# State input stored in 8 KB rows and read back in 1 KB rows, heavy weight pieces issued by SyncE in order of free slots, first chunk evicted three units later

## The chip, the cores and the metric

The kernel runs on all 8 cores of one Trainium2 chip, each core on an eighth of the queries. The time is that of one launch in device microseconds, set by the slowest core. Nothing is exchanged between the cores; every core reads the same weights for itself.

## What is computed

One decoder layer on 512 positions of width 2048, all in fp32: RMS norm, one projection to q, k, v, the state input u (1024 columns) and two gates; dilated window attention in 12 heads; an S5 state space branch on u (64 groups of 16 channels, 64 complex states each); the merge of both through sigmoid gates, an output projection, and a SwiGLU block of width 5632.

```python
h = rms_norm(x, norm_mix_pre)
q, k, v, u, gate_a, gate_s = split(h @ w_in)
y = gelu(s5_ssm(u, ...))                       # u: every position, 1024 channels
merged = sigmoid(gate_a) * attn_branch + sigmoid(gate_s) * (y @ w_glu_v) * sigmoid(y @ w_glu_g)
x = x + rms_norm(merged @ w_out, norm_mix_post)
return x + rms_norm((silu(h2 @ w_ffn_gate) * (h2 @ w_ffn_up)) @ w_ffn_down, norm_ffn_post)
```

## The kernel before, in words

**Weights.** They are cut into pieces of 1 MB (128 partitions of 8 KB). An own piece ("p", m) serves only the 64 positions of this core: `own_piece` (line 682) multiplies it in 8 matmuls of 512 columns. Four of them make one chunk of 512 output columns. The state input u is needed for all 512 positions and at more than fp32r precision, so its weights are 8 heavy pieces ("h", 0) to ("h", 7), buffer `raw<-wh`. Each is split into a high and a low part, ScalarE first (`split_hi`, line 933), then VectorE (`split_lo`, line 1176, written over the raw piece), and TensorE multiplies it in four quarters of 12 matmuls (lines 610 to 633).

**Order.** `unit_order` writes the order of TensorE's work out: quarters ("q", h, k) with own pieces between them, then key states and key scores ("g", "s"), token sums ("x"), and from there own pieces only. s counts the units, and every engine walks the same list and does its share of each step at a fixed s. Within the heavy quarters own piece 2 is unit 12, own pieces 19 and 37 are units 39 and 65. `hop(x)` builds the state tables and multiplies them with u, from unit 39 on.

**Loads.** SyncE (SP) issues the list LOADS in order and waits before each load until its slot is free (`slot_is_free`, line 505 for a slot whose last piece was used). In the heavy quarters the own pieces have four slots, and one or two more. Two slots hold heavy pieces. Heavy pieces 0 and 1 are in LOADS; 2 to 7 are issued by ScalarE on its own queue (`load_heavy`, line 1029), behind `split_hi(h, 3)` in its program, a point at which the piece two back has been used up. The first own pieces go into the slots of the inputs x.

**The path of u.** `heavy_results(c)` (line 1203) multiplies the sums in PSUM by the row factors `rstd_b` into `u_st`, once behind four column tiles and twice behind two (U_HEAVY). ScalarE stores each tile in a DMA of its own (`store_u`, line 1020): 8 DMAs of 128 rows of 2 KB to the DRAM tensor `u_d`. SP reads it back (`load_u`, lines 549 to 556), in front of own pieces 19, 37 and 53: it waits for the stores and issues 8 DMAs, one for each class of positions, of rows of 64 floats (256 B). That is 512 rows a DMA for the first part and 256 for the other two. They go into `u_all`, which the hops read.

**Evictions.** When chunk n has ended, ScalarE copies it out of PSUM with the row factor (`evict`, line 972) one step later, TensorE folds it (`fold_chunk`, line 758) one step later too, and `turned(n)` follows a step behind. Chunk 0 ends with unit 14. Its eviction waits for `rs_ready`, the end of the norm's chain: TensorE's sum of squares behind unit 13, VectorE, a square root on ScalarE, VectorE again.

Of the kernel before, what the change touches and what calls it, by code (L numbers as in the profile page):

```python
# [22 lines left out]
F32 = mybir.dt.float32  # L23
# [5 lines left out]
P = 128  # L29
# [144 lines left out]


LAST_STATES = max(HOP_AT) + 1
U_LOAD_AT = (19, 37, M_KEY + 5)
# [10 lines left out]
def own_up_to(m):  # L188
    return sum(1 for piece in STREAM[:m + 1] if piece[0] == "own")


# [58 lines left out]

LOADS = [("h", 0), ("x", 0), ("x", 1), ("h", 1), ("x", 2), ("x", 3)] + own_units(0, PIECES)

# [76 lines left out]
def build(nc, A, out):  # L329
    ctx = ExitStack()  # L330
    with ctx:
# [25 lines left out]
        x_sum = at_kb("x_sum", 128, [P, SEQ])  # L357
        u_st = at_kb("u_st", 144, [P, 4, SEQ])
        b_raw = at_kb("b_raw", 148, [P, 2, PAIRS, CH])
# [67 lines left out]
        ps = ctx.enter_context(nc.psum_tensor("ps", [P, 8, 512], F32))  # L427
        u_d = nc.dram_tensor("u_d", [SSM, SEQ], F32, kind="Internal").ap()

# [14 lines left out]
        u_ev, u_kept = sem("u_ev"), sem("u_kept")  # L444
        u_stored = [sem(f"u_stored{t}") for t in range(4)]
        u_in = [sem(f"u_in{c}") for c in range(3)]
# [22 lines left out]
        def t_bank(n, width=4 * OWN):  # L469

            if n < C_WIDE:
                c = 4 * OWN * (n % 2) if width <= 4 * OWN else 0
                return ps[:, 6, c:c + width]
            return ps[:, n % 2, 0:width]

        def tiles(ap):
# [8 lines left out]
        def _(sp):  # L485
# [23 lines left out]
            def slot_is_free(load):  # L509
                kind, i = load  # L510
                if kind == "p":
                    slot, prev = RAW_SLOTS[i]
                    kb = RAW_KB[slot]
                    if prev >= 0:
                        piece_is_used(prev)
                    elif slot < OWN_RAW:
                        x_is_used(slot)
                    elif kb in A_KB:
                        sp.wait_ge(keys_done, kb // 8 + 1)
                    elif kb == DIST_KB:  # L520
# [24 lines left out]
            def load_u(c):  # L545

                first, n = U_HEAVY[c]
                for t in range(first % 4, first % 4 + n):
                    sp.wait_ge(u_stored[t], 16 * (c > 0) + 16)
                if c == 1:  # L550
                    sp.wait_ge(w_made, HALF)
                groups = slice(8 * (first % 4), 8 * (first % 4 + n))
                row = P * first
                for lag in range(LAG):
                    col = OWN * CLASSES.index(LAG - 1 - lag)
                    sp.dma_start(u_all[CH * lag:CH * lag + CH, groups, :],  # L556
                                 u_d[row:row + P * n, col:col + OWN].rearrange("(g i) n -> i g n", i=CH)
                                 ).then_inc(u_in[c], 16)
# [35 lines left out]
        def _(pe):  # L594
# [170 lines left out]
            def hop(x):  # L765
# [14 lines left out]
                else:  # L780
                    pe.wait_ge(gt_copied, 2 * b + 2)
                    pe.wait_ge(u_in[u_chunk_of(b)], 16 * LAG)
                    for e in range(BP):
                        for ri in range(2):
                            for gh in range(2):
                                g = 2 * (BP * (b % HALF) + e) + gh
# [106 lines left out]
            for s, unit in enumerate(UNITS):  # L893
# [22 lines left out]
                if s in TURN_X2_AT:  # L916
                    turn_x2(TURN_X2_AT.index(s))
                n = ended_at(s - 1)
                if n is not None and s != ffn and n < C_DOWN:
                    fold_chunk(n)  # L920
                n = ended_at(s - 3)
                if n is not None and C_OUT <= n < C_FFN - 1:
# [4 lines left out]
        def _(act):  # L927
# [165 lines left out]
            for s, unit in enumerate(UNITS):  # L1093
# [8 lines left out]
                n = ended_at(s - 1)  # L1102
                if n is not None and s != ffn:
                    evict(n)
                n = ended_at(s - 2)
# [22 lines left out]
                for c, (first, n) in enumerate(U_HEAVY):  # L1128
                    if s == AT["q", first + n - 1, 3] + 2:
                        for t in range(first % 4, first % 4 + n):  # L1130
                            store_u(c, t)
                if s == LAST_STATES:
# [29 lines left out]
        def _(dve):  # L1162
# [30 lines left out]
            def heavy_results(c):  # L1193
# [4 lines left out]
                if c == 0:  # L1198
                    dve.wait_ge(b_made, 1)
                for t in range(first % 4, first % 4 + n):  # L1200
# [4 lines left out]
                nc.vector.tensor_copy(u_own[:, first:first + n, :], u_st[:, first % 4:first % 4 + n, OWN_COLS]  # L1205
                                      ).then_inc(u_kept, 1)

# [78 lines left out]
            def states_copy(x):  # L1286
# [7 lines left out]
                if b in (4, 6):  # L1294
                    for t in (b - 4, b - 3):
                        dve.wait_ge(u_stored[t], 32)
                nc.vector.tensor_copy(s_t[:, BP * b:BP * b + BP, :, :].rearrange("p e r n -> p (e r n)"), ps[:, 7, :]
# [166 lines left out]
            for s, unit in enumerate(UNITS):  # L1464
                if 0 < s and UNITS[s - 1][0] == "g":
                    state_low(*UNITS[s - 1][1:])
                if s == ffn:
                    turned(C_FFN - 1)
                    norm_factors()
                    ffn_input()  # L1470
                n = ended_at(s - 3)
                if n is not None:
                    later(n)
                n = ended_at(s - 2)
                if n is not None and n != C_FFN - 1:
# [256 lines left out]
```

## Time and profile before

| | |
|---|---|
| Time, 3 runs | 850.78 us median, 845.22 to 872.1 |
| The profiled execution's own time | 848.35 us |
| Its span, slowest core (core 5) | 846.8 us |
| Spans of the other cores | 834.0 to 845.1 us |
| TensorE busy | 694.9 us, 82% |
| VectorE, ScalarE, GpSimd busy | 198.2, 131.8, 88.8 us |
| Read from HBM per core | 268.63 MB, 320 GB/s over the span |
| DMA packets | 49956, of which 14065 under 512 B |

The span is what the slowest core's instructions cover, and the time is 1.6 us above it. All times inside are counted from the start of core 5's span.

### The profile page before, as it was taken

The page shows a single profiled execution, that of the slowest core. Times are in us where ns is not written, and L with a number is a line of the kernel's source. Part 1 is how long each engine was busy: PE and PEld are TensorE (multiplying, and loading weights), DVE is VectorE, ACT ScalarE, POOL GpSimd, SP SyncE. Part 2 cuts the span into 40 slices and gives each one's busy share as a digit, 9 for nine tenths or more (in the row PEclk, how much of TensorE's full clock was granted, in tenths as well). Part 3 has the DMA queues.
Part 4 walks back from the last instruction along what each step waited for, and adds up shares of the span by engine and source line. Part 5 has one row for each costly group of instructions (what it writes and reads, how often), then busy time and mean ns, then how long its engine had stood idle before and what let it go on. Part 6 is the DMA issues. An engine that isn't in the chain of part 4 may idle for free.

```text
span 846.8 us, 10605 instructions; the slowest of 8 cores (834.0 to 846.8 us)
## 1 busy us (share of the span) xinstructions
PE 694.9 (82%) x3729; PEld 348.9 (41%) x3729; DVE 198.2 (23%) x525; ACT 131.8 (16%) x222; POOL 88.8 (10%) x102
## 2 busy tenths in 40 slices
PE   5989989998989999999969967787766776666564
PEld 4555546554488449644434422222222222111111
DVE  3553301657554676001122000000000000000001
ACT  5531112111012033122011100010000000000010
POOL 0038608423000300000011000000000000000000
PEclk9989999999979999999988999999999999999999
DMA  8979999999999999999999999999999999999994
GB/s 221 330 236 334 307 257 337 327 272 313 302 250 317 344 346 344 324 346 342 347 330 345 346 343 336 343 348 340 340 339 346 344 340 337 343 344 342 330 345 168
DMA packets 49956, 271.94 MB, mean 321 GB/s; under 512 B 14065, under 2 KB 14577, under 8 KB 18161
## 3 DMA queue, kind: packets, MB, share of 16 engines
q1 hardware_dynamic: 47746, 262.36, 93.2%
q10 hardware_dynamic: 2160, 8.91, 3.1%
q8 instruction: 32, 0.52, 0.2%
q14 instruction: 18, 0.15, 0.1%
HBM read 268.63 MB, written 2.62 MB: 320 GB/s over the span
## 4 chain that ended last, share of the span: by engine, by line
SPq 46%; PE 31%; DMA 16%; DVE 3%; issue 2%; ACT 1%; DVEq 0%; ACTq 0%
SPq L575 43%; PE ps L682 11%; DMA raw<-w 10%; PE ps L633 3%; PE ps L620 3%; PE ps L673 2%; SPq L556 2%; DMA raw<-wh 2%; PE ps L758 2%; DMA u_d<-u_st 2%; PE ps L716 2%; DMA raw<-x_t 2%; PE ps L700 1%; PE ps L678 1%; PE ps L787 1%
## 5 line engine op out<-in xcount | busy, mean ns | idle before, releaser
L682 PE MATMUL ps<-raw,h_st 128*64 128x512 f32 x704 | 170.3, 609 | 64.1 <-DMA raw<-w 58.1
L682 PE MATMUL ps<-raw,f_st 128*64 128x512 f32 x352 | 85.6, 601 | 48.7 <-DMA raw<-w 48.7
L682 PEld LDWEIGHTS ps<-raw,h_st 128*64 128x64 f32 x704 | 50.2, 138 | 166.3 <-issue 165.1
L682 PE MATMUL ps<-raw,h_dil 128*64 128x512 f32 x416 | 98.0, 600 | 7.7 <-DMA raw<-w 7.7
L682 PEld LDWEIGHTS ps<-raw,f_st 128*64 128x64 f32 x352 | 25.6, 136 | 107.9 <-issue 107.8
L758 PEld LDWEIGHTS ps<-fold,ev 128*128 128x128 f32 x408 | 49.8, 191 | 38.3 <-issue 37.8
L1273 DVE TENSOR_TENSOR f_st<-ps,act_t 128x256 f32<-128x256 f32 x11 | 4.7, 425 | 243.8 <-PE ps L758 243.8
L758 PE MATMUL ps<-fold,ev 128*128 128x64 f32 x408 | 56.1, 279 | 3.3 <-ACT ev L972 3.3
L682 PEld LDWEIGHTS ps<-raw,h_dil 128*64 128x64 f32 x416 | 27.2, 136 | 57.4 <-issue 56.9
L972 ACT ACTIVATE ev<-ps,rstd 128x512 f32<-128x512 f32 x22 | 15.1, 687 | 177.7 <-PE ps L682 176.3
L633 PE MATMUL ps<-a_both,heavy_high 128*128 128x512 f32 x128 | 41.3, 403 | 0.0
L1176 DVE TENSOR_TENSOR heavy_low<-raw,heavy_high 128x512 fp32r<-128x512 f32 x32 | 26.3, 836 | 60.9 <-ACT heavy_high L933 60.5
L620 PE MATMUL ps<-a_both,heavy_high 128*128 128x512 f32 x96 | 32.8, 424 | 4.3 <-DVE heavy_low L1176 4.3
L1225 DVE TENSOR_TENSOR y_tok<-ps,ev 64x512 f32<-64x512 f32 x4 | 2.8, 688 | 126.6 <-ACT ev L952 126.6
L682 PE MATMUL ps<-raw,y_st 128*64 128x512 f32 x128 | 30.8, 619 | 0.0
L682 PE MATMUL ps<-raw,m_st 128*64 128x512 f32 x128 | 29.2, 598 | 0.0
L673 PE MATMUL ps<-raw,h_dil 128*128 128x512 f32 x64 | 28.3, 595 | 0.0
L1581 POOL TENSOR_TENSOR bl<-ptmp 128x512 f32<-128x512 f32 x16 | 21.0, 1310 | 66.9 <-PE ps L777 65.0
L633 PEld LDWEIGHTS ps<-a_both,heavy_high 128*128 128x128 f32 x128 | 22.8, 188 | 9.7 <-issue 5.7
L633 PE MATMUL ps<-a_both,heavy_low 128*128 128x512 f32 x64 | 25.1, 392 | 0.0
L620 PEld LDWEIGHTS ps<-a_both,heavy_high 128*128 128x128 f32 x96 | 18.7, 202 | 15.3 <-issue 11.7
L972 ACT ACTIVATE ev<-ps,rstd_c 128x512 f32<-128x512 f32 x14 | 9.6, 687 | 82.1 <-PE ps L682 65.4
(220 smaller groups left out, 699.3 us busy)
## 6 DMA issues: line engine op xcount, KB each, us to landing
raw<-w SPq DMA_DIRECT2D x234, 1024.0 KB, 32.1
raw<-wh ACTq DMA_DIRECT2D x6, 1024.0 KB, 12.5
raw<-x_tok SPq DMA_DIRECT2D x4, 1024.0 KB, 15.3
raw<-x_t SPq DMA_DIRECT2D x3, 1024.0 KB, 13.5
u_d<-u_st ACTq DMA_DIRECT2D x8, 256.0 KB, 7.3
raw<-w SPq DMA_DIRECT2D x8, 256.0 KB, 24.6
raw<-wh SPq DMA_DIRECT2D x4, 256.0 KB, 7.9
raw<-x_t SPq DMA_DIRECT2D x4, 256.0 KB, 7.5
```

The lines of the kernel that those rows point to most:

```text
L556: sp.dma_start(u_all[CH * lag:CH * lag + CH, groups, :], u_d[row:row + P * n, col:col + OWN].rearrange("(g i) n -> i g n", i=CH)).then_inc ...
L575: sp.dma_start(raw[slot][:, :], source(load)).then_inc(raw_in[slot], 16)
L620: mm = nc.tensor.matmul(ps[:, t, :], st[:, cols[t]], mv, start=False, stop=last and i == 2)
L633: mm = nc.tensor.matmul(ps[:, bank + t, :], st[:, cols], mv, start=kt == 0 and i == 0, stop=kt == KT - 1 and i == 2)
L673: mm = nc.tensor.matmul(o, h_dil[:, 4 * j + k, :], w[:, k, :], start=first and k == 0, stop=last and k == 3)
L678: mm = nc.tensor.matmul(o[rows, cols], px[:, j % 2, k, head, :], w[:, k, cols], start=first and k < 2 and head == 0, stop=last and k >= 2 ...
L682: mm = nc.tensor.matmul(o[rows, :], own(4 * j + k), w[:, k, :], start=first and k < 2, stop=last and k >= 2)
L716: mm = nc.tensor.matmul(ps[:, 2 + x, 0:KEY_COLS[x]], st, mv[:, blocks, :, :], start=kt == 0 and r == 0, stop=kt == KT - 1 and r == 2)
L758: mm = nc.tensor.matmul(o, src[:, P * i:P * i + P], fold[:, :], start=True, stop=n != C_VO)
L972: nc.scalar.activation(dst, ps[:, 4 + n % 2, :], ACT.Copy, scale=scale).then_inc(ev_done, 1)
L1176: tt(heavy_low[h % 2][:, cols], raw[slot_of(("h", h))][:, cols], heavy_high[:, cols].bitcast(F32), ALU.subtract).then_inc(lo_ready, 1)
L1581: tt(bl[b % 2][:, :, ri, :, :], t0, t1, op).then_inc(bl_ready, 1)
```

## The change

1. **Store and read back.** There are three DRAM tensors `u_d[c]`, one for each part. `heavy_results` writes `u_st` so that a partition holds, for each class of positions, the 64 values of all n tiles side by side (n = 4, 2, 2). Each part is stored in one DMA of 128 rows of n times 2 KB (8 KB, 4 KB, 4 KB), and read back in 8 DMAs of 128 rows of n times 256 B (1 KB, 512 B, 512 B). The slots of `u_all` change order, and `hop` finds its slot by `u_slot`. Three semaphores take the place of four, and SP waits for one store where it waited for four or two.
2. **Heavy pieces.** ("h", 2) to ("h", 7) come into LOADS: the second in front of own piece 2, each other one in front of the first own piece whose slot comes free after the last quarter of heavy piece h - 2. SP waits for `heavy_done` first. `load_heavy` is gone from ScalarE. The pieces land in front of own pieces 2, 5, 10, 16, 23 and 31.
3. **Chunk 0.** Its eviction, its fold and what follows them come three units later (`ended(s, d)`); other chunks stay.

```diff
+def u_slot(b, i):
+    c = u_chunk_of(b)
+    tile, block = divmod(2 * BP * b + i - 8 * U_HEAVY[c][0], 8)
+    return U_SLOT[c] + U_HEAVY[c][1] * block + tile
+def ended(s, d):
+    n = ended_at(s - d)
+    return 0 if ended_at(s - d - 3) == 0 else None if n == 0 else n
-LOADS = [("h", 0), ("x", 0), ("x", 1), ("h", 1), ("x", 2), ("x", 3)] + own_units(0, PIECES)
+def load_order():
+    first = [("h", 0), ("x", 0), ("x", 1), ("h", 1), ("x", 2), ("x", 3)]
+    rest = own_units(0, PIECES)
+    for h in range(2, HEAVY):
+        at = next(i for i, (kind, m) in enumerate(rest) if kind == "p" and (
+            m == 2 if h == 2 else RAW_SLOTS[m][1] >= 0 and piece_at(RAW_SLOTS[m][1]) > AT["q", h - 2, 3]))
+        rest.insert(at, ("h", h))
+    return first + rest
...
+                if kind == "h" and i >= 2:
+                    sp.wait_ge(heavy_done, 4 * (i - 1))
...
-                first, n = U_HEAVY[c]
-                for t in range(first % 4, first % 4 + n):
-                    sp.wait_ge(u_stored[t], 16 * (c > 0) + 16)
+                n = U_HEAVY[c][1]
+                sp.wait_ge(u_stored[c], 16)
...
-                    col = OWN * CLASSES.index(LAG - 1 - lag)
-                    sp.dma_start(u_all[CH * lag:CH * lag + CH, groups, :],
-                                 u_d[row:row + P * n, col:col + OWN].rearrange("(g i) n -> i g n", i=CH)
+                    at = n * OWN * CLASSES.index(LAG - 1 - lag)
+                    sp.dma_start(u_all[CH * lag:CH * lag + CH, slots, :].rearrange("i (g t) n -> i g (t n)", t=n),
+                                 u_d[c][:, at:at + n * OWN].rearrange("(g i) m -> i g m", i=CH)
...
-            def store_u(c, t):
-                row = 512 * (c > 0) + P * t
-                act.wait_ge(u_ev, row // P + 1)
-                act.dma_start(u_d[row:row + P, :], u_st[:, t, :]).then_inc(u_stored[t], 16)
+            def store_u(c):
+                first, n = U_HEAVY[c]
+                act.wait_ge(u_ev, first + n)
+                act.dma_start(u_d[c], u_flat(c)).then_inc(u_stored[c], 16)
-            def load_heavy(h):
-                slot = slot_of(("h", h))
-                act.dma_start(raw[slot][:, :], A["wh"][h]).then_inc(raw_in[slot], 16)
...
-                n = ended_at(s - 1)
+                n = ended(s, 1)
                 if n is not None and s != ffn:
                     evict(n)
...
-                    if k == 3 and h < HEAVY - 1:
-                        load_heavy(h + 1)
...
-                for t in range(first % 4, first % 4 + n):
-                    if c:
-                        dve.wait_ge(u_stored[t], 16)
-                    tt(u_st[:, t, :], ps[:, t, :], rstd_b[:, :], ALU.mult).then_inc(u_ev, 1)
+                if c:
+                    dve.wait_ge(u_stored[0], 16)
+                u = u_flat(c).rearrange("p (l t n) -> p l t n", t=n, n=OWN)
+                for t in range(n):
+                    tt(u[:, :, t, :], ps[:, first % 4 + t, :].rearrange("p (l n) -> p l n", n=OWN),
+                       rstd_b[:, :].rearrange("p (l n) -> p l n", n=OWN), ALU.mult).then_inc(u_ev, 1)
```

## Rows read from the trace of the kernel before

**Rows 1.** The page: busy time by engine, and 40 slices of 21 us.

```profile
PE 694.9 (82%) x3729; PEld 348.9 (41%) x3729; DVE 198.2 (23%) x525; ACT 131.8 (16%) x222; POOL 88.8 (10%) x102
...
PE   5989989998989999999969967787766776666564
...
GB/s 221 330 236 334 307 257 337 327 272 313 302 250 317 344 346 344 324 346 342 347 330 345 346 343 336 343 348 340 340 339 346 344 340 337 343 344 342 330 345 168
```

**Rows 2.** The page: the chain that ended last, by line.

```profile
SPq L575 43%; PE ps L682 11%; DMA raw<-w 10%; PE ps L633 3%; PE ps L620 3%; PE ps L673 2%; SPq L556 2%; DMA raw<-wh 2%; PE ps L758 2%; DMA u_d<-u_st 2%; PE ps L716 2%; DMA raw<-x_t 2%; PE ps L700 1%; PE ps L678 1%; PE ps L787 1%
```

**Rows 3.** Windows of core 5; the last three columns: TensorE clock, DMA share, GB/s.

```profile
48.00:60.00 12.00, 12.00 (x49) 7.47 (x48) 7.57 (x24) 4.65 (x9) 3.19 (x3) 0.87 0.48 167
...
111.00:120.00 9.00, 9.00 (x45) 4.90 (x45) 1.30 (x2) 1.53 (x3) 0.00 (x0) 1.00 1.23 188
...
183.00:192.00 9.00, 9.00 (x44) 4.45 (x41) 3.94 (x5) 2.81 (x5) 6.14 (x5) 1.00 0.91 198
...
246.00:255.00 9.00, 9.00 (x61) 9.00 (x62) 4.25 (x14) 1.20 (x2) 0.00 (x0) 0.83 0.84 191
...
300.00:816.00 516.00, 404.89 (x2131) 173.56 (x2129) 56.87 (x168) 62.17 (x111) 4.92 (x2) 0.99 1.00 341
```

**Rows 4.** The same view of all cores: cores 0, 6 and 7.

```profile
48.00:60.00 12.00, 12.00 (x53) 7.09 (x53) 7.74 (x24) 4.65 (x9) 3.40 (x3) 0.95 0.59 205
108.00:126.00 18.00, 15.72 (x72) 7.88 (x72) 1.29 (x2) 2.22 (x4) 0.00 (x0) 1.00 1.11 237
...
48.00:60.00 12.00, 10.71 (x46) 5.69 (x42) 6.16 (x21) 1.75 (x3) 6.86 (x6) 1.00 1.00 393
...
48.00:60.00 12.00, 12.00 (x53) 6.42 (x51) 7.79 (x22) 4.72 (x10) 4.14 (x3) 0.95 0.59 195
108.00:126.00 18.00, 14.46 (x66) 7.61 (x64) 1.30 (x2) 2.22 (x4) 0.00 (x0) 0.95 1.13 252
```

**Rows 5.** The chain in order of time: start, us, what.

```profile
25.96 17.67 DMA raw<-wh
45.45 8.39 PE ps L620 x24
...
74.25 2.99 PE ps L620 x12
...
94.05 15.92 DMA u_d<-u_st
```

**Rows 6.** TensorE in order of time; in brackets its idle time before.

```profile
40.12 1.94 PE L682 MATMUL ps<-raw,h_dil 128*64 128x512 f32 x8
...
124.35 1.94 PE L682 MATMUL ps<-raw,h_dil 128*64 128x512 f32 x8 [3.55 <-DMA raw<-w]
...
195.51 1.94 PE L682 MATMUL ps<-raw,h_dil 128*64 128x512 f32 x8 [2.36 <-DMA raw<-w]
199.69 1.94 PE L682 MATMUL ps<-raw,h_dil 128*64 128x512 f32 x8 [1.31 <-DMA raw<-w]
```

**Rows 7.** The queues of SP and ScalarE in order of time.

```profile
17.21 6.04 SPq L575 DMA_DIRECT2D raw<-w  x2
23.30 0.64 SPq L577 DMA_DIRECT2D b_raw<-ssm_b  x1
...
110.04 6.14 SPq L556 DMA_DIRECT2D u_all<-u_d  x8
...
175.79 12.52 SPq L556 DMA_DIRECT2D u_all<-u_d  x8
...
238.72 12.98 SPq L556 DMA_DIRECT2D u_all<-u_d  x8
```

**Rows 8.** ScalarE in order of time around chunk 0's eviction.

```profile
50.27 0.33 ACTq L1029 DMA_DIRECT2D raw<-wh  x1
...
65.62 0.69 ACT L972 ACTIVATE ev<-ps,rstd_c 128x512 f32<-128x512 f32 x1 [2.31 <-DVE rstd_c L1310]
```

**Rows 9.** DMA packets from 112 to 118 us.

```profile
DMA packets 3614, 1.04 MB, mean 173 GB/s; under 512 B 3597, under 2 KB 3597, under 8 KB 3597
```

More of the change, by code:

```diff
@@ L173, in u_chunk_of @@
     return 0 if b < 4 else 1 if b < 6 else 2
+U_SLOT = (0, 0, 16)
+def u_slot(b, i):
+    c = u_chunk_of(b)
+    tile, block = divmod(2 * BP * b + i - 8 * U_HEAVY[c][0], 8)
+    return U_SLOT[c] + U_HEAVY[c][1] * block + tile
 LAST_STATES = max(HOP_AT) + 1
@@ L248 @@
 RAW_SLOTS = own_slots()
-LOADS = [("h", 0), ("x", 0), ("x", 1), ("h", 1), ("x", 2), ("x", 3)] + own_units(0, PIECES)
+def load_order():
[6 more added lines that the diff above has]
+    return first + rest
+LOADS = load_order()
 TILEWISE = (("h", 0), ("x", 0), ("p", PIECES - 2), ("p", PIECES - 1))
@@ L357, in build @@
         x_sum = at_kb("x_sum", 128, [P, SEQ])
-        u_st = at_kb("u_st", 144, [P, 4, SEQ])
+        u_st = at_kb("u_st", 144, [P, 4 * SEQ])
         b_raw = at_kb("b_raw", 148, [P, 2, PAIRS, CH])
@@ L427, in build @@
         ps = ctx.enter_context(nc.psum_tensor("ps", [P, 8, 512], F32))
-        u_d = nc.dram_tensor("u_d", [SSM, SEQ], F32, kind="Internal").ap()
+        u_d = [nc.dram_tensor(f"u_d{c}", [P, n * SEQ], F32, kind="Internal").ap() for c, (_, n) in enumerate(U_HEAVY)]
         raw_in = [sem(f"raw_in{i}") for i in range(len(RAW_KB))]
@@ L444, in build @@
         u_ev, u_kept = sem("u_ev"), sem("u_kept")
-        u_stored = [sem(f"u_stored{t}") for t in range(4)]
+        u_stored = [sem(f"u_stored{c}") for c in range(3)]
         u_in = [sem(f"u_in{c}") for c in range(3)]
@@ L474, in t_bank, with u_flat @@
             return ps[:, n % 2, 0:width]
+        def u_flat(c):
+            return u_st[:, 0:4 * SEQ] if c == 0 else u_st[:, 2 * SEQ * (c - 1):2 * SEQ * c]
         def tiles(ap):
@@ L545, in load_u @@
             def load_u(c):
-                first, n = U_HEAVY[c]
-                for t in range(first % 4, first % 4 + n):
-                    sp.wait_ge(u_stored[t], 16 * (c > 0) + 16)
+                n = U_HEAVY[c][1]
+                sp.wait_ge(u_stored[c], 16)
                 if c == 1:
                     sp.wait_ge(w_made, HALF)
-                groups = slice(8 * (first % 4), 8 * (first % 4 + n))
-                row = P * first
+                slots = slice(U_SLOT[c], U_SLOT[c] + 8 * n)
                 for lag in range(LAG):
-                    col = OWN * CLASSES.index(LAG - 1 - lag)
-                    sp.dma_start(u_all[CH * lag:CH * lag + CH, groups, :],
-                                 u_d[row:row + P * n, col:col + OWN].rearrange("(g i) n -> i g n", i=CH)
+                    at = n * OWN * CLASSES.index(LAG - 1 - lag)
+                    sp.dma_start(u_all[CH * lag:CH * lag + CH, slots, :].rearrange("i (g t) n -> i g (t n)", t=n),
+                                 u_d[c][:, at:at + n * OWN].rearrange("(g i) m -> i g m", i=CH)
                                  ).then_inc(u_in[c], 16)
@@ L785, in hop @@
                             for gh in range(2):
-                                g = 2 * (BP * (b % HALF) + e) + gh
+                                g = u_slot(b, 2 * e + gh)
                                 mm = nc.tensor.matmul(
@@ L917, in _ @@
                     turn_x2(TURN_X2_AT.index(s))
-                n = ended_at(s - 1)
+                n = ended(s, 1)
                 if n is not None and s != ffn and n < C_DOWN:
                     fold_chunk(n)
-                n = ended_at(s - 3)
+                n = ended(s, 3)
                 if n is not None and C_OUT <= n < C_FFN - 1:
@@ L1101, in _ @@
                     root()
-                n = ended_at(s - 1)
+                n = ended(s, 1)
                 if n is not None and s != ffn:
                     evict(n)
-                n = ended_at(s - 2)
+                n = ended(s, 2)
                 if n is not None and n != C_FFN - 1:
@@ L1129, in _ @@
                     if s == AT["q", first + n - 1, 3] + 2:
-                        for t in range(first % 4, first % 4 + n):
-                            store_u(c, t)
+                        store_u(c)
                 if s == LAST_STATES:
@@ L1199, in heavy_results @@
                     dve.wait_ge(b_made, 1)
-                for t in range(first % 4, first % 4 + n):
-                    if c:
-                        dve.wait_ge(u_stored[t], 16)
-                    tt(u_st[:, t, :], ps[:, t, :], rstd_b[:, :], ALU.mult).then_inc(u_ev, 1)
+                if c:
[4 more added lines that the diff above has]
+                       rstd_b[:, :].rearrange("p (l n) -> p l n", n=OWN), ALU.mult).then_inc(u_ev, 1)
                 dve.wait_ge(u_ev, first + n)
-                nc.vector.tensor_copy(u_own[:, first:first + n, :], u_st[:, first % 4:first % 4 + n, OWN_COLS]
-                                      ).then_inc(u_kept, 1)
+                nc.vector.tensor_copy(u_own[:, first:first + n, :], u[:, LAG - 1, :, :]).then_inc(u_kept, 1)
             def state_low(j, i):
@@ L1294, in states_copy @@
                 if b in (4, 6):
-                    for t in (b - 4, b - 3):
-                        dve.wait_ge(u_stored[t], 32)
+                    dve.wait_ge(u_stored[u_chunk_of(b)], 16)
                 nc.vector.tensor_copy(s_t[:, BP * b:BP * b + BP, :, :].rearrange("p e r n -> p (e r n)"), ps[:, 7, :]
@@ L1470, in _ @@
                     ffn_input()
-                n = ended_at(s - 3)
+                n = ended(s, 3)
                 if n is not None:
                     later(n)
-                n = ended_at(s - 2)
+                n = ended(s, 2)
                 if n is not None and n != C_FFN - 1:
```

## The prediction

> **What bounds the kernel now.** I read the page's busy shares first. TensorE is busy 82% of the span, the others far less [rows 1]. The slices tell more: from the thirteenth on (273 us) the core moves about 344 GB/s, and TensorE's share falls to six and seven tenths from the nineteenth on. Before that TensorE is near 99% and the transfers dip: 221, 236, 257, 272 and 250 GB/s [rows 1]. The chain agrees: 43% of it is SP issuing weight loads at line 575, into a queue that is full [rows 2]. So 300 to 816 us is a stretch of transfers at 341 GB/s with a DMA share of 1.00 [rows 3], and nothing that the compute engines do there matters. What an edit before 300 us is worth is how much earlier the same bytes have passed. The last pieces then land earlier by as much, and the tail behind them keeps its length.
>
> So I measure the dips by their shortfall against 341 GB/s. Core 5 loses 12 x (1 - 167/341) = 6.1 us from 48 to 60, 9 x (1 - 188/341) = 4.0 from 111 to 120, 9 x (1 - 198/341) = 3.8 from 183 to 192, and 9 x (1 - 191/341) = 4.0 from 246 to 255 [rows 3]. The last three are where SP reads u back, from 110.04, 175.79 and 238.72 [rows 7]. They come to 11.8 us.
>
> **The read-back.** Before, the parts are 8 x 512 = 4096, 2048 and 2048 packets of 256 B (2.1 MB). Between 112 and 118 us some 3600 packets pass and only 1.04 MB, at a DMA share that is full [rows 9]: 600 packets a microsecond is the limit there, not bytes. After, it is 1024 packets in each part, of 1 KB, 512 B and 512 B. No row shows packets of these sizes, so I bound them. At line rate they cost 1.05/0.341 = 3.1 us, 1.5 and 1.5. At 600 packets a microsecond each part costs 1.7 us, which is under the 3.1 of the first and 0.2 above the 1.5 of the others. If packets of 512 B cost twice what packets of 256 B do, it is 3.4 us each, that is 1.9 us above line rate twice. I take 0.2, since in rows 9 the number of packets sets the pace. The remainder is then 0.4 us, at worst 3.8. SP also gets through its 8 issues sooner: they took 6.14, 12.52 and 12.98 us [rows 7], longer where the queue was full, and four to five loads whose slots had come free stood behind them. With 128 rows in each, like a weight load, I expect some 4 us; as no transfer starves meanwhile, I leave 1 us over all three for it. Saved: 11.8 - 0.4 - 1 = 10.4 on core 5, with 7.0 and 11.8 as ends.
>
> Its stores lose nothing. Four stores of 2 KB rows took until 94.05 + 15.92 = 109.97 us to land, and SP stood at line 549 for that [rows 5, 7]. One of 8 KB rows starts after the fourth product, 2 us later than the first did, and moves the same 1 MB; if it gets half the rate beside the weights it takes 6 us and lands about 102. That also frees SP from 5 us of waiting with own piece 19 behind it. TensorE's stalls of 3.55, 2.36 and 1.31 us [rows 6] are for the pieces held behind the first two read-backs, and go. I do not add them: the transfers are counted already, and TensorE must only keep up. The products on VectorE write in runs of 64 values; even at twice their time they hide, VectorE being busy 23% [rows 1]. If that cover went, they would cost some 0.7 us each, for eight.
>
> **The heavy pieces.** ScalarE issues piece 2 at 25.96, and it lands 17.67 us later [rows 5]. TensorE ends own piece 1 at 40.12 + 1.94 = 42.06 [rows 6] and starts at 45.45, a stall of 3.4 us. It then runs at half clock for a while: 24 matmuls take 8.39 us where 12 take 2.99 at full clock [rows 5], a further 2.4. Together 5.8. After, SP issues piece 2 right behind `b_raw`, at about 26.2, with own pieces 0, 1 and `b_raw` (2.6 MB, 7.7 us at 341) in front of it at most [rows 7], and own pieces 2 and 3 behind it instead of beside it. It lands by 26.2 + 7.7 + 3.1 + 1 = 38; from landing to TensorE took 1.8 us before [rows 5], so 39.8, ahead of 42.06. The stall goes, and the half clock with it. Own piece 2 is then used 5.8 us sooner and own piece 6 follows into its slot, which ends the dip of 48 to 60 [rows 3]. Piece 3, issued at 50.27 by a ScalarE that had stood behind other work [rows 8], now goes out when piece 1 is used up, at about 40 us. The 1 MB then fills part of the same dip. Gain on core 5: 5.8 by TensorE, 6.1 by bytes; I take 5.8. Behind each heavy piece on SP stands the next own piece; both wait for a point of TensorE's list close to each other, so that the new wait on `heavy_done` costs 0, and at most one own piece's 3.1 us for each of six.
>
> **Chunk 0.** ScalarE waits 2.31 us for the norm before the eviction at 65.62 [rows 8], and TensorE's fold stands behind that. Three units later the norm is done. TensorE's stall before the fold is at most that wait, so 0 to 2.3 us; from 60 to 87 us the transfers are near their rate anyway. I take 0.5. The two units that lie between hide the later fold, and nobody needs the gate before the merge.
>
> **The sum, and the shared memory.** On core 5: 10.4 + 5.8 + 0.5 = 16.7. Not all of this counts. The cores dip unlike each other: from 48 to 60 cores 0, 6 and 7 move 205, 393 and 195 GB/s, while over 300 to 816 us nobody exceeds 341 [rows 3, 4]. Core 6 gains in that dip while its neighbours lose, so a part of a dip is repaid. Over the eight cores (the first and the last are in rows 4) the mean of that window is 222 GB/s, a shortfall of 4.2 in place of 6.1. From 108 to 126 us cores 0 and 7 have 237 and 252, so in the read-back all dip together. I therefore take 4.2 for the heavy pieces and 9.5 for the read-back: 4.2 + 9.5 + 0.5 = 14.2 us off 848.35, or 834.2 for the profiled execution. The median of the three runs is 2.4 above that execution, so 850.78 - 14.2 = 836.6; I say 836.5.
>
> The trace has the 393 beside 195, and the Trainium skill (HBM Reference, Access) says why one should expect it: two cores share a domain's bandwidth, and one that streams alone gets well above its share. By that rule a lull filled by its partner is worth nothing, and the sum above would keep only what both cores of a pair lose.
>
> **Rivals.**
> (a) The lulls were mostly repaid, as core 6 shows [rows 4]. Only the read-back's first part, where all dip together, counts in full, the rest by half: 4.0 + 3.9 + 2.1 = 10, so 841. For it speaks the 393; against, that the slices up to 300 us are low in sum.
> (b) The move to SP does nothing by itself, since both queues feed the same DMA engines and own pieces 0, 1 and `b_raw` are ahead either way: 9.5 + 0.5 = 10, so 841. Against it speaks that piece 2 took 17.67 us for what is 3.1 us of bytes and 7.7 ahead of it [rows 5].
> The Trainium skill (DMA: Bandwidth & Descriptors, Issuing engines are not separate DMA queues) has (b)'s rule: another issuer saves only the sequencer's time. By it the sum would be 10.
> (c) Everything lands: the third read-back's end also lets SP refill the slots freed in the key scores, and TensorE's stalls of 7.2 us [rows 6] pull the slots along. The full 16.7 and 2 to 3 more: 19, so 832.
> (d) Slower: a heavy piece in SP's one queue goes ahead of own pieces that TensorE needs sooner, in the stretch from 120 to 235 us. It decides where an own piece lands less than 3.1 us before its use, as own pieces 19 and 37 do now [rows 6]. If that came for all six, 6 x 3.1 = 18.6 are lost, and 9.5 are gained: 860.
>
> **How the numbers follow.** Chances: forecast 0.58, (a) 0.14, (b) 0.08, (c) 0.15, (d) 0.05. The forecast's own spread, by the bounds of its terms, is 831 to 841. The range takes in (a) to (c) and a part towards (d): 829 to 846. A measurement of this kernel tells about 2%, that is 17 us, from no change. Below 833.8 lie most of (c) and a sixth of the forecast: 0.26. Above 867.8 lies next to nothing: 0.02. The rest is 0.72.
>
> **What would show it.** Right: three read-backs of about 3 us without a dip below 300 GB/s; the issues of line 556 at some 4 us for each part; TensorE starting heavy piece 2 right behind own piece 1, at 42 us and full clock; no stall before own pieces 19 and 37; the rate of 341 reached some 14 us earlier and kept. Wrong: packets of 512 B at the pace of 300 a microsecond, a new stall of TensorE on `raw<-w` from 120 to 235 us, or a rate under 341 after 300 us.

## The result, and the profile after

The changed kernel takes **837.05 us** (median of 5 runs, 835.59 to 873.99); the kernel before, run beside it, takes 850.78 (5 runs, 845.22 to 872.1). The ratio is **0.9864, with a 95% interval of 0.9834 to 0.9894**: some 1.4% faster, within the 2% that count here as no change. The forecast was 836.5. The medians here and below are of all runs; the ratios leave out the runs in which a die (cores 0 to 3 or 4 to 7) showed a lower clock and took longer, and on the chip of E5 to E7, where cores 4 to 7 did so in every run, only cores 0 to 3 are compared. The profiled execution took 837.05 us, 11.3 less than that of before; core 7 is now the slowest, with a span of 835.5. So the total came out as predicted. Its terms did not, and most of what follows is about that.

The page after, beside [rows 1] and [rows 2]: busy time, the slices of 21 us, the chain by line. L605 is the line that was L575.

```profile
PE 692.4 (83%) x3729; PEld 347.2 (42%) x3729; DVE 201.6 (24%) x525; ACT 131.6 (16%) x222; POOL 90.3 (11%) x102
...
PE   5999989999899999999969966787676776566565
...
GB/s 224 326 327 334 314 293 342 322 318 301 299 319 336 345 335 341 333 346 336 345 338 341 336 346 340 344 337 346 339 347 338 341 338 343 344 338 343 339 331 114
...
SPq L605 38%; PE ps L712 14%; DMA raw<-w 14%; PE ps L663 4%; PE ps L650 3%; PE ps L788 3%; PE ps L703 2%; PE ps L746 2%; DMA raw<-wh 2%; PE ps L730 1%; DMA u_d<-u_st 1%; PE ps L708 1%; DMA raw<-x_t 1%; PE ps L817 1%; PE ps L807 1%
```

The structure is the same: TensorE first, transfers from some 270 us on. The slices that read 236, 257, 272, 250 are gone, but 293, 301 and 299 are left where the forecast had full rate. The windows of core 5 say where, beside [rows 3]; the read-backs are issued 5 to 10 us earlier on core 5, and the windows with them.

```profile
48.00:60.00 12.00, 12.00 (x54) 6.29 (x53) 7.80 (x22) 4.72 (x9) 4.74 (x4) 1.00 0.90 306
103.00:112.00 9.00, 9.00 (x44) 5.60 (x45) 1.29 (x2) 2.11 (x4) 0.00 (x0) 1.00 1.06 186
173.00:182.00 9.00, 9.00 (x44) 4.30 (x43) 5.18 (x13) 1.12 (x2) 1.17 (x1) 1.00 1.01 290
234.00:243.00 9.00, 9.00 (x49) 9.00 (x48) 2.12 (x7) 0.60 (x1) 0.00 (x0) 0.62 1.00 264
```

The dip of 48 to 60 us went, 167 to 306 GB/s. The dip of the first read-back did not, and the other two went in part: **186, 290 and 264 GB/s** where 188, 198 and 191 stood. By the prediction's measure, the shortfall against 341, core 5 lost 11.8 us there before and now loses 9 x (1 - 186/341) = 4.1, 1.3 and 2.0, in sum 7.5. Core 7, the slowest, has the same picture; its steady stretch is at 341 as before:

```profile
104.00:113.00 9.00, 9.00 (x44) 4.77 (x45) 1.29 (x2) 1.42 (x3) 0.00 (x0) 1.00 1.03 213
114.00:120.00 6.00, 3.21 (x16) 1.79 (x17) 0.00 (x0) 0.59 (x2) 0.54 (x1) 1.00 1.02 393
174.00:183.00 9.00, 9.00 (x44) 4.79 (x44) 5.86 (x11) 2.81 (x5) 4.86 (x4) 1.00 1.00 283
...
290.00:805.00 515.00, 402.71 (x2119) 172.58 (x2118) 56.86 (x168) 60.63 (x110) 4.92 (x2) 0.98 1.00 341
```

The chain of core 7 in order of time, beside [rows 5]: start, duration, what.

```profile
26.75 13.78 DMA raw<-wh
42.35 5.68 PE ps L650 x24
...
86.81 11.28 DMA u_d<-u_st
103.72 12.94 DMA raw<-w
```

Heavy piece 2 lands at 26.75 + 13.78 = 40.53 (43.63 before), and its 24 matmuls take 5.68 us and no longer 8.39. The store lands at 98.09 (109.97 before), after 11.28 us where the last of four took 15.92. TensorE of core 7, beside [rows 6]:

```profile
42.35 0.70 PE L650 MATMUL ps<-a_both,heavy_high 128*128 128x512 f32 x2 [0.60 <-DVE heavy_low L1198]
...
116.79 1.94 PE L712 MATMUL ps<-raw,h_dil 128*64 128x512 f32 x8 [3.11 <-DMA raw<-w]
...
188.08 1.94 PE L712 MATMUL ps<-raw,h_dil 128*64 128x512 f32 x8
```

The stall ahead of heavy piece 2 is down to 0.60 us. That ahead of own piece 19 is still 3.11 (3.55 on core 5 before), those near piece 37 are gone. SP's queue, beside [rows 7]:

```profile
26.75 0.38 SPq L605 DMA_DIRECT2D raw<-wh  x1
...
85.99 7.66 SPq L605 DMA_DIRECT2D raw<-w  x3
98.15 5.47 SPq L586 DMA_DIRECT2D u_all<-u_d  x8
103.72 5.55 SPq L605 DMA_DIRECT2D raw<-w  x4
...
168.17 5.04 SPq L586 DMA_DIRECT2D u_all<-u_d  x8
...
226.92 5.63 SPq L586 DMA_DIRECT2D u_all<-u_d  x8
```

The eight issues take 5.47, 5.04 and 5.63 us (6.14, 12.52 and 12.98 before). From 93.65 to 98.15 SP stands still: it waits for the store. ScalarE, beside [rows 8], still waits for the norm before chunk 0's eviction, only with nobody behind it now:

```profile
62.44 0.69 ACT L1002 ACTIVATE ev<-ps,rstd_c 128x512 f32<-128x512 f32 x1 [2.42 <-DVE rstd_c L1332]
```

And the packets of core 7 from 104 to 113 us, beside [rows 9]: a DMA share of 1.03 at 213 GB/s, though there are few small packets left.

```profile
DMA packets 1264, 1.92 MB, mean 213 GB/s; under 512 B 142, under 2 KB 1157, under 8 KB 1157
```

**The whole budget.** I took the windows of all eight cores of each profile up to 300 us and summed the shortfall of their mean rate against 341 GB/s, in us. The kernels of one block ran on one chip; TensorE's clock and its stalls differ a little between chips, so compare within a block.

| kernel | 20-48 | 48-60 | 60-87 | 87-126 | 126-300 | sum | median, us |
|---|---|---|---|---|---|---|---|
| before | 1.1 | 4.2 | 3.6 | 7.3 | 12.1 | 28.3 | 850.78 |
| changed | 0.7 | 0.7 | 0.8 | 3.8 | 9.6 | 15.6 | 837.05 |
| E1 rows | 1.2 | 2.9 | 4.8 | 7.7 | 11.9 | 28.5 | 853.64 |
| E2 heavy pieces | 1.1 | 0.8 | 4.7 | 10.5 | 14.4 | 31.4 | 856.43 |
| E3 chunk 0 | 1.0 | 2.7 | 2.4 | 6.1 | 12.4 | 24.6 | 849.46 |
| E4 heavy, chunk 0 | 0.9 | 0.9 | 1.7 | 8.7 | 14.8 | 27.1 | 852.53 |
| R0 before again | 1.2 | 3.0 | 5.2 | 8.9 | 14.4 | 32.8 | 856.47 |
| E8 rows, chunk 0 | 1.2 | 2.4 | 1.8 | 4.2 | 11.5 | 21.2 | 847.14 |
| R2 changed again | 1.0 | 0.8 | 1.8 | 4.4 | 10.8 | 18.9 | 845.87 |

Within each block the sums move with the mean span of the eight cores in the same profile: by 12.7 us for 10.5 between before and changed, 6.8 for 7.5 between E2 and E3, 2.5 for 3.0 between E3 and E4, 13.9 for 13.1 between R0 and R2. The time of a launch, set by its slowest core, scatters more: E2 and E3 lie 7.0 us apart in the medians and 11.3 in the profiled executions. So the prediction's currency, bytes not moved before 300 us, holds to some 2 us of the mean span. What it priced in that currency is tested below.

### The profile page after: what moved, and what is told of

Same layout as the page of the kernel before. It is cut to its first block, busy times and chain, and to the rows that moved or that the text cites. A ratio compares the mean times of both kernels' runs of the same rounds, so it can differ in the third digit from the quotient of the medians.

```text
span 835.5 us, 10592 instructions; the slowest of 8 cores (824.2 to 835.5 us)
## 1 busy us (share of the span) xinstructions
PE 692.4 (83%) x3729; PEld 347.2 (42%) x3729; DVE 201.6 (24%) x525; ACT 131.6 (16%) x222; POOL 90.3 (11%) x102
## 4 chain that ended last, share of the span: by engine, by line
SPq 40%; PE 35%; DMA 18%; DVE 3%; issue 2%; ACT 1%; DVEq 0%; ACTq 0%
SPq L605 38%; PE ps L712 14%; DMA raw<-w 14%; PE ps L663 4%; PE ps L650 3%; PE ps L788 3%; PE ps L703 2%; PE ps L746 2%; DMA raw<-wh 2%; PE ps L730 1%; DMA u_d<-u_st 1%; PE ps L708 1%; DMA raw<-x_t 1%; PE ps L817 1%; PE ps L807 1%
## 5 line engine op out<-in xcount | busy, mean ns | idle before, releaser
L663 PE MATMUL ps<-a_both,heavy_high 128*128 128x512 f32 x128 | 41.3, 403 | 0.0
L650 PE MATMUL ps<-a_both,heavy_high 128*128 128x512 f32 x96 | 30.6, 400 | 2.2 <-DVE heavy_low L1198 2.2
L703 PE MATMUL ps<-raw,h_dil 128*128 128x512 f32 x64 | 28.3, 595 | 0.0
L982 ACT ACTIVATE ev<-ps 64x512 f32<-64x512 f32 x4 | 2.4, 592 | 124.1 <-PE ps L712 124.1
## 6 DMA issues: line engine op xcount, KB each, us to landing
raw<-x_tok SPq DMA_DIRECT2D x4, 1024.0 KB, 11.9
u_d<-u_st ACTq DMA_DIRECT2D x1, 1024.0 KB, 11.3
```

The costliest lines, as they stand in the source:

```text
L650: mm = nc.tensor.matmul(ps[:, t, :], st[:, cols[t]], mv, start=False, stop=last and i == 2)
L663: mm = nc.tensor.matmul(ps[:, bank + t, :], st[:, cols], mv, start=kt == 0 and i == 0, stop=kt == KT - 1 and i == 2)
L703: mm = nc.tensor.matmul(o, h_dil[:, 4 * j + k, :], w[:, k, :], start=first and k == 0, stop=last and k == 3)
```

## The experiments

**E1 to E4: the parts alone and two together** (one chip; before ran there at 855.12). E1 is the changed kernel without parts two and three:

```diff
-LOADS = load_order()
+LOADS = [("h", 0), ("x", 0), ("x", 1), ("h", 1), ("x", 2), ("x", 3)] + own_units(0, PIECES)
...
-    return 0 if ended_at(s - d - 3) == 0 else None if n == 0 else n
+    return ended_at(s - d)
...
+                    if k == 3 and h < HEAVY - 1:
+                        load_heavy(h + 1)
```

> The row sizes of the store and the read-back alone (part 1), heavy pieces on ScalarE and chunk 0's eviction as before. The prediction's sum says 9.5 us less than before (ratio 0.989). The rival from comparing the two traces: the first read-back of the changed kernel still moves some 210 GB/s for 9 us, so the rows are worth 5 us or less (0.994 or more), and the rest came from the two other parts.

Measured: 853.64 us, 0.9975 [0.9947, 1.0004]. The rows alone are worth some 2 us, not 9.5, and the interval takes in none.

E2 is the kernel before with SP loading the heavy pieces:

```diff
+LOADS = load_order()
...
+                if kind == "h" and i >= 2:
+                    sp.wait_ge(heavy_done, 4 * (i - 1))
...
-                    if k == 3 and h < HEAVY - 1:
-                        load_heavy(h + 1)
```

> The heavy pieces on SP alone (part 2). The prediction's sum says 4.2 us less (0.995). The rival: 16 MB pass 4.4 us earlier in the changed kernel and 28 MB 7.7 us earlier, so the heavy pieces are worth 5 to 8 us (0.991 to 0.994). If queues do not matter (rival b), 0.

Measured: 856.43 us, 1.0007 [0.9979, 1.0034]: nothing. Yet the step itself does what was said of it. In the table the shortfall of 48 to 60 us is 0.8, the least of its block, and TensorE starts own piece 18 at 118.7 us (mean of the cores) where E1, on the same chip, with the pieces on ScalarE and the new rows, has 122.9. It is nearly all given back before own piece 19: 126.4 against 126.8.

E3 is the kernel before with the eviction, the fold and what follows them of chunk 0 three units later:

```diff
-                n = ended_at(s - 1)
+                n = ended(s, 1)
```

(and the same at the five other places).

> Chunk 0's eviction three units later alone (part 3). The prediction's sum says 0.5 us less. The rival: it removes TensorE's stall at the fold (1.1 to 2.1 us on seven cores, 6.2 on core 6) and lets ScalarE issue heavy piece 4 earlier, so up to 3 us.

Measured: 849.46 us, 0.9931 [0.9905, 0.9958]. **Chunk 0, priced at 0.5 us, is the largest part when alone: 5.9.** Core 5, from which it was priced, had one of the shortest stalls. This is TensorE of core 6 in the kernel before:

```profile
64.91 1.94 PE L758 MATMUL ps<-fold,ev 128*128 128x64 f32 x8 [6.20 <-ACT ev L972]
```

The eight cores wait 1.87, 2.03, 1.14, 1.19, 2.12, 1.12, 6.20 and 2.08 us for that fold. Four of them, cores 0, 1, 6 and 7, are also granted less than full clock from 60 to 75 us (0.77, 0.89, 0.77, 0.89). Core 0 in that window, before:

```profile
60.00:75.00 15.00, 13.13 (x48) 7.53 (x44) 7.26 (x9) 5.30 (x7) 12.20 (x29) 0.77 1.00 301
```

and after the change:

```profile
60.00:75.00 15.00, 15.00 (x69) 8.44 (x66) 6.02 (x7) 3.57 (x5) 11.77 (x34) 1.00 1.00 330
```

48 matmuls against 69. In E3 TensorE is busy all 15.00 us of that window on all eight cores, where before it was on none. Its clock is not full there: core 0 is granted 0.88.

```profile
60.00:75.00 15.00, 15.00 (x62) 9.07 (x64) 7.68 (x10) 5.32 (x7) 12.34 (x27) 0.88 0.96 305
```

E3 ran on another chip than these traces of before, so its partner is E1, on the same chip and with chunk 0 as before. There the eight cores wait 3.2 us for the fold in the mean, and the fold of chunk 1 starts at 85.5 us, against 80.8 in E3. So 3.2 of these 4.7 us are the stall. In the rest TensorE's mean granted clock from 60 to 75 us is 0.85 in E1 and 0.91 in E3; no run shows what that alone is worth. The rival's second half did not come: ScalarE issues heavy piece 4 at 71.6 us in E3 and at 68.2 in E1, later and not earlier.

E4 has the edits of E2 and E3.

> Parts 2 and 3 together, the rows as before: the changed kernel without the new rows. The prediction's terms say 4.7 us less than before and 9.5 us more than the changed kernel. The rival says 7 to 8 us less than before, 5 to 6 more than the changed kernel.

Measured: 852.53 us, 0.9967 [0.9943, 0.9992]. With chunk 0 already later, the heavy pieces on SP **cost** 3.1 us. The table places it: 87 to 126 us loses 8.7 in place of 6.1. SP's queue on core 5 of E4 shows a part of how:

```profile
86.00 8.49 SPq L594 DMA_DIRECT2D raw<-w  x3
105.55 6.25 SPq L575 DMA_DIRECT2D u_all<-u_d  x8
111.91 2.65 SPq L594 DMA_DIRECT2D raw<-w  x4
```

SP is through with its loads at 94.49 and then stands for 11.1 us in front of the read-back, waiting for the four stores. They were issued 85.03 to 87.46, and the last lands at 105. Core 4 of E4 has such a store in its chain:

```profile
88.90 18.59 DMA u_d<-u_st
```

SP's queue on core 5 of the kernel before, on a third chip (R0):

```profile
87.10 14.25 SPq L575 DMA_DIRECT2D raw<-w  x5
109.47 8.00 SPq L556 DMA_DIRECT2D u_all<-u_d  x8
117.56 11.81 SPq L575 DMA_DIRECT2D raw<-w  x6
```

There the stores are issued from 92.70 and the pause is 8.1 us. One core can mislead here, so this is the mean of the eight cores of each profile, in us (before and changed on the first chip, E1 to E4 on the second, R0, E8 and R2 on the third):

| kernel | store issued from | read-back issued from | between | SP's pause | first load behind it | own piece 19 on TensorE | TensorE's stall before it |
|---|---|---|---|---|---|---|---|
| before | 93.1 | 109.0 | 15.9 | 7.3 | 117.4 | 125.2 | 3.4 |
| changed | 86.6 | 97.9 | 11.3 | 4.5 | 103.2 | 116.2 | 2.8 |
| E1 rows | 96.2 | 107.8 | 11.6 | 3.7 | 114.2 | 126.8 | 2.0 |
| E2 heavy pieces | 90.8 | 110.5 | 19.7 | 10.4 | 116.4 | 126.4 | 5.7 |
| E3 chunk 0 | 89.9 | 103.8 | 13.9 | 4.5 | 113.2 | 121.6 | 1.7 |
| E4 heavy, chunk 0 | 86.8 | 106.8 | 20.0 | 10.2 | 112.7 | 122.3 | 5.0 |
| R0 before again | 95.2 | 110.9 | 15.7 | 6.6 | 119.6 | 127.9 | 3.1 |
| E8 rows, chunk 0 | 90.1 | 101.3 | 11.2 | 3.6 | 107.3 | 119.5 | 1.5 |
| R2 changed again | 89.0 | 100.5 | 11.5 | 4.0 | 105.9 | 118.3 | 1.4 |

An earlier TensorE alone does not make the pause longer: in E3 it is 4.5 us. It is over 10 us in the two kernels that have the heavy pieces in SP's queue and the store in 2 KB rows. There the stores take 20 us to land, for 13.9 to 15.9 with the pieces on ScalarE. From E3 to E4 the store goes out 3.1 us earlier and lands 3.0 us later, and TensorE's stall before own piece 19 grows from 1.7 to 5.0 us. With 8 KB rows the store takes 11.2 to 11.6 us, wherever the heavy pieces are issued. Why the small rows suffer from the heavy pieces in SP's queue, no run shows.

**E8 and R2: the heavy pieces, once the rows are there** (the third chip; before ran there at 856.47). E8 has the edits of E1 except that of `ended`: parts one and three, the heavy pieces on ScalarE. R2 is the changed kernel.

> The changed kernel with heavy pieces 2 to 7 back on ScalarE (parts 1 and 3). By the prediction's terms it is 4.2 us slower than the changed kernel. The rival: the heavy pieces on SP gain at heavy piece 2 and lose the same before own piece 19, as parts 2 and 3 together were 3 us slower than part 3 alone; then this is within 2 us of the changed kernel, or faster.

> The changed kernel beside the two next ones and a trace of the kernel before, on one chip. Before against this one gave 0.9864 on the first chip, and 855.84 against 861.65 us (0.993) on a chip whose one die ran at a lower clock. If the parts add up (0.9975, 1.0007, 0.9931): 0.991. If the rows are worth more with heavy pieces on SP: 0.987.

> The kernel before, for its trace on the same chip: TensorE's start of own pieces 4, 19, 20, 36 and of key piece 0 is compared piece by piece. On the first chip they were 67.6, 125.2, 132.8, 192.4 and 232.2 us in the mean of the cores, and 59.2, 116.2, 123.6, 183.1 and 221.8 in the changed kernel.

Measured: E8 847.14 us, 0.9887 [0.9854, 0.992]; R2 845.87, 0.9872 [0.9824, 0.9921]; R0's own execution 857.01. The heavy pieces on SP are now worth 1.3 us, which is within the noise of both; without the new rows they cost 3.1. SP of core 5 in E8:

```profile
84.89 12.54 SPq L592 DMA_DIRECT2D raw<-w  x4
101.53 5.67 SPq L573 DMA_DIRECT2D u_all<-u_d  x8
107.31 22.76 SPq L592 DMA_DIRECT2D raw<-w  x7
```

and in R2:

```profile
85.97 7.66 SPq L605 DMA_DIRECT2D raw<-w  x3
97.69 5.48 SPq L586 DMA_DIRECT2D u_all<-u_d  x8
103.26 5.99 SPq L605 DMA_DIRECT2D raw<-w  x4
```

One store of 8 KB rows, issued at 90.56 and 86.80, is landed by 101.5 and 97.7, and the pause is 4.1 us in both. The first own load behind the read-back goes out at 117.56 in R0, 111.91 in E4 (another chip), 107.31 in E8 and 103.26 in R2. TensorE's start of own piece 19 follows it: 125.3, 121.6, 119.6 and 115.6 us on core 5, and 127.9, 122.3, 119.5 and 118.3 in the mean of the cores. From R0 to R2 that mean is 9.6 us earlier, and at key piece 0 it is 12.1 (237.2 and 225.1). No run has the new store with the old read-back, so that the store is what lets the earlier TensorE through is argued from these rows, and from E5 and E6 below, where a faster read-back brought nothing.

**E5 to E7 and R1: why the read-back stays under line rate.** The four ran on another chip, where before took 861.65 us. They are compared with each other only, and their traces on core 1. R1 is the changed kernel.

> The changed kernel once more, beside the variants on one chip. The three single parts gave ratios of 0.9975, 1.0007 and 0.9931 to before, parts 2 and 3 together 0.9967. If the parts add up, 0.991; if the first measurement (0.9864) holds, the rows are worth 1% with the heavy pieces on SP and a quarter of that without them.

E5 lets each of the eight DMAs write all 128 partitions, with the same bytes in the same sizes; other rows of u arrive, so the output is another one.

```diff
-                    sp.dma_start(u_all[CH * lag:CH * lag + CH, slots, :].rearrange("i (g t) n -> i g (t n)", t=n),
-                                 u_d[c][:, at:at + n * OWN].rearrange("(g i) m -> i g m", i=CH)
+                    sp.dma_start(u_all[:, U_SLOT[c] + n * lag:U_SLOT[c] + n * lag + n, :].rearrange("p t n -> p (t n)"),
+                                 u_d[c][:, at:at + n * OWN]
```

> The changed kernel, but each of the 8 read-back DMAs of a part writes its 128 packets of 1 KB (512 B) to all 128 partitions, not to 16 of them. It so reads other rows into u_all than the state space branch needs: the output is another, sizes and counts stay. Theory P (the read-back is held by its 16 destination partitions, so by bytes): the first one's 1 MB passes in 3 to 4 us in place of 9, the window rises from 213 to over 300 GB/s, no stall before own piece 19 (1.4 to 4.2 us now), 3 to 5 us less than the changed kernel. Theory N (number or size of packets) and theory H (the memory's 8 KB row pitch): no difference.

E6 reads each part back in one DMA of whole rows (output another one, too):

```diff
+                    sp.dma_start(u_all[:, slots, :].rearrange("p t n -> p (t n)"), u_d[c][:, :]
+                                 ).then_inc(u_in[c], 16 * LAG)
```

> The changed kernel, with each part read back in one DMA of 128 rows of 8 KB (4 KB) to all partitions: other rows than needed, the output is another. The floor for the read-back's bytes: 3.1, 1.5 and 1.5 us. Both P and N: 4 to 7 us less than the changed kernel. If it is no faster than the changed kernel, the read-back does not matter any more at all.

E7 pads the rows of `u_d` by 1088 values, so that they don't lie 8 KB apart:

```diff
-        u_d = [nc.dram_tensor(f"u_d{c}", [P, n * SEQ], F32, kind="Internal").ap() for c, (_, n) in enumerate(U_HEAVY)]
+        u_d = [nc.dram_tensor(f"u_d{c}", [P, n * SEQ + U_PAD], F32, kind="Internal").ap() for c, (_, n) in enumerate(U_HEAVY)]
```

> The changed kernel with 1088 floats of padding behind each row of the three DRAM tensors, so that the pitch is no power of two. Theory H (row pitch in memory): the read-back gets faster, 3 us or more less. P and N: no difference (within 0.3%).

Measured: R1 855.84, E5 856.10, E6 857.27, E7 854.81 us, all within 0.3%. The longest span of cores 0 to 3 is 850.0 us for before, 837.8 for R1, 840.5 for E5, 839.9 for E6 and 839.6 for E7 (medians). So the changed kernel is at 0.986 of before here too, and none of the three variants beats it. The windows of core 1 from 104 to 114 us, in the order R1, E5, E6, E7:

```profile
104.00:114.00 10.00, 10.00 (x49) 5.81 (x46) 1.29 (x2) 2.11 (x4) 0.00 (x0) 1.00 1.02 206
```

```profile
104.00:114.00 10.00, 10.00 (x50) 5.80 (x45) 1.29 (x2) 2.11 (x4) 0.00 (x0) 1.00 0.97 289
```

```profile
104.00:114.00 10.00, 10.00 (x49) 5.94 (x50) 1.29 (x2) 1.42 (x3) 0.00 (x0) 1.00 1.00 309
```

```profile
104.00:114.00 10.00, 10.00 (x49) 6.38 (x48) 1.29 (x2) 2.11 (x4) 0.00 (x0) 1.00 1.06 224
```

In the mean of all eight cores, from 2 to 12 us behind the first issue of the read-back, it is 218, 272, 309 and 231 GB/s. The number and size of the packets are the same in R1 and E5, so what a DMA writes matters: **16 partitions or all 128**. It is not all of it. Core 1 of R1, E5 and E6, in the same order:

```profile
107.00:110.00 3.00, 3.00 (x19) 1.96 (x19) 0.13 (x1) 1.13 (x3) 0.00 (x0) 1.00 0.88 145
110.00:113.00 3.00, 3.00 (x15) 1.21 (x12) 1.16 (x2) 0.29 (x1) 0.00 (x0) 1.00 1.12 197
```

```profile
107.00:110.00 3.00, 3.00 (x20) 1.96 (x20) 0.24 (x1) 1.24 (x3) 0.00 (x0) 1.00 0.86 163
110.00:113.00 3.00, 3.00 (x16) 1.20 (x13) 1.05 (x2) 0.17 (x1) 0.00 (x0) 1.00 1.09 412
```

```profile
107.00:110.00 3.00, 3.00 (x16) 0.86 (x13) 1.29 (x2) 1.39 (x3) 0.00 (x0) 1.00 1.05 336
110.00:113.00 3.00, 3.00 (x15) 2.17 (x12) 0.00 (x0) 0.00 (x0) 0.00 (x0) 1.00 0.99 295
```

For the first 3 us of small packets E5 is as slow as R1, 163 against 145 GB/s, and only then fast; E6, with 8 KB rows, has no such dip. So the number or size of the packets counts too. E5 also reads the rows of `u_d` one after another, where the changed kernel takes every 16th; that order is not tested apart. The row pitch (E7) moves the mean by 13 GB/s.

A faster read-back shows in no time here. TensorE is busy 10.00 of 10 us in all four rows, and in R1 it waits only 0.4 us before own piece 19 in the mean of the cores, against 2.8 on the first chip. So there was little to win here; on the first chip it was not tried.

**E9: is it that the 16 partitions are neighbours?** The changed kernel, with each DMA writing every eighth partition; the tables that meet u are turned to match. It ran with E8 and R2.

```diff
-                    sp.dma_start(u_all[CH * lag:CH * lag + CH, slots, :].rearrange("i (g t) n -> i g (t n)", t=n),
+                    sp.dma_start(u_all[lag:P:LAG, slots, :].rearrange("i (g t) n -> i g (t n)", t=n),
```

> The changed kernel with the contraction over (class, channel) in the other order, so that each read-back DMA writes every eighth partition and not 16 neighbours; same bytes, packets and output. If it is the neighbourhood of the 16 partitions that holds the read-back (1 MB in 9 us at 213 GB/s, packets of 1 KB at 46 to 114 ns), the first part passes in 5 to 6 us as in the run that wrote all partitions. As TensorE is busy throughout from 120 to 235 us, the time falls by 1 us at most.

Measured: 845.74 us, 0.9886 [0.985, 0.9923]; core 4 moves 236 GB/s from 102 to 112 us against 244 in R2. In the mean of the cores, from 2 to 12 us behind the first issue, it is 234 against 219, far from the 272 of E5. Neighbourhood is at most a small part of it. Whether it is the small number of partitions of a DMA as such, the order of the rows in DRAM, or that the packets which one DMA engine writes in a row go to the same partition, stays open. No version beats the changed kernel by more than the runs can tell.

## Why the prediction was right in its total and wrong in its terms

- **The measure.** Right: shortfall against 341 up to 300 us. It fell by 12.7 us, the profiled time by 11.3 and the mean span by 10.5. The forecast had 14.2. (The full rate starts with the fourteenth slice, at 275 us, and not with the thirteenth; nothing in the sum hangs on it.)
- **Chunk 0: 0.5 predicted, 5.9 alone.** The step that failed is "TensorE's stall before the fold is at most that wait, so 0 to 2.3 us". It was read on one core, whose clock stays at 1.00 there. Core 6 waits 6.20, and four cores run at a lower clock around it. The mean stall of the eight is 2.2 us, and 3.2 on the chip of E3 (read in E1). That is over half of the 5.9; that the lower clock and later slots are the rest is not shown. The sentence that "the transfers are near their rate anyway" was wrong as well: 60 to 87 us had a shortfall of 3.6 in the mean, of which 2.8 went.
- **The heavy pieces: 4.2 predicted, about 0 measured** (0.6 slower alone, 3.1 slower on chunk 0, 1.3 faster in the full change). The direct effect was read well: landing 40.5 for 38, TensorE at 42.35 and full clock, a shortfall of 0.7 for 4.2 from 48 to 60 us. What failed is taking it as kept, and "the new wait on `heavy_done` costs 0, and at most one own piece's 3.1 us", which looked at that wait alone. The load of own piece 19 stands on SP behind a wait for a store, and in E2 and E4 that store takes some 20 us in place of 14 to 16; TensorE's stall before own piece 19 is 5.0 to 5.7 us there, and 1.7 and 2.0 in E3 and E1. Rival (b), that the move does nothing, was right of the part alone, but not for its reason, since piece 2 did come 3 us sooner. By the rule of the Trainium skill (DMA: Bandwidth & Descriptors, Issuing engines are not separate DMA queues) the move saves only issuing time; E2's 1.0007 agrees in the total, the landing of piece 2 and the 0.8 of 48 to 60 us do not.
- **The rows: 9.5 predicted, 2 alone, 3.8 on chunk 0 (E3 to E8, as ratios 0.9931 and 0.9887), and 8 on both others** (E4 to R2, 0.9967 and 0.9872, each against before on its own chip: 0.95% of 853). By the intervals of the ratios these are uncertain by 2.4, 3.6 and 4.7 us. The last is near the term, by another way. The failed step is "three read-backs of about 3 us without a dip below 300 GB/s": with the number of packets down to a quarter, the first still ran at 186 GB/s on core 5 and 213 on core 7. 600 packets a microsecond [rows 9] was no limit for the new rows: on core 7, 1264 packets took 9 us at a full DMA share. In E5 the destination counts as well; whether it did in [rows 9] is open. Over all cores the three windows of 9 us gained only 3.0 us (means of 181, 262 and 259 GB/s became 218, 298 and 300). Core 5's 198 and 191 were well under the other cores', so the 11.8 us to be won were 8.5 in the mean. The step from 10.4 to 9.5 for the eight cores was taken from the first window alone, and names no row for its size.
- **The store** was in the prediction as a side remark ("lands about 102", "frees SP from 5 us of waiting") and not in the sum. It landed at 98. It is the likeliest lever: store to read-back takes 11.5 us in R2 for 15.7 in R0 and 20.0 in E4, and the earlier TensorE of the two other parts arrives at own piece 19. It was not tried alone. The stall there was said to go and stayed (3.11 on core 7; 2.8 in the mean of the cores for 3.4); it moved 9 us earlier with all the rest.
- **The other signs.** The issues were to take some 4 us and took 5.0 to 5.6. Stalls at piece 37 went. Key piece 0 is started 10.4 us earlier (221.8 for 232.2, mean of the cores), and the 341 of the steady stretch is kept. Rival (a), that the lulls were mostly repaid, did not come: of 12.7 us of shortfall, 10.5 are in the mean span. Nor did (c)'s 832. Rival (d), a heavy piece ahead of own pieces that TensorE needs sooner, did not come in the full change; E4's loss looks like it but goes with SP's longer wait for the store.

Two errors of opposite sign, -5.4 for chunk 0 and +4 for the heavy pieces, and a third term that came out about right for another reason, made a sum that fits. That it came within 1 us of the median is luck. The three parts alone come to 2.1 - 0.6 + 5.9 = 7.4 us, and the whole to 11.6 on the first chip and 10.9 on the third (by the ratios). These differ by no more than the intervals allow; that the parts depend on each other rests on the heavy pieces, which cost 3.1 us with the old rows and nothing measurable with the new ones.

## What to carry to other kernels

Parts of a change that each make one engine earlier need not add up: each is worth what the next in-order wait lets through. So follow an earlier start to the next wait of the issuing engine, and price the wait that comes last (here a store on the way to DRAM ahead of a read-back) first. And read a stall on all cores before pricing it: one core's 1.1 us was another's 6.2, and core 5's pause of 8.5 us in E3 was 4.5 in the mean.

## What the hardware showed that I had not expected

- A DMA that writes rows of 1 KB to 16 partitions runs, beside weight loads, at 206 GB/s in its window; the same bytes and sizes to 128 partitions at 289; whole 8 KB rows at 309. These are windows of 10 us on core 1; in the mean of the cores it is 218, 272 and 309. The first 3 us of 1 KB packets to 128 partitions still ran at 163.
- Four stores of 2 KB rows (1 MB) beside weight loads of 8 KB rows had landed 13.9 us (E3) to 20.0 us (E4) after the first issue, one store of 8 KB rows 11.2 to 11.6 us after it (E8, E1; means of the cores). The Trainium skill (DMA: Bandwidth & Descriptors, Queues, rings and completion order) has each DMA engine take turns between queues, a packet of descriptors at a time; by that rule smaller descriptors get a smaller share, and the trace agrees in direction. It does not account for the 13.9 and 20.0 us of the same 2 KB rows, and no run here separates it.
- From 114 to 120 us, after the read-back, the eight cores move 373 to 422 GB/s all at once (393 on core 7), though none exceeds 342 over the steady stretch. So a part of a lull is paid back even when all cores dip together, where the prediction counted it in full. (What the prediction draws on there, the Trainium skill's HBM Reference, stands in its section Specifications (TRN2).)
